# Block 1 attention by head pairs, with input units 4 to 9 as halves ahead of its steps, the first output unit begun inside, and the K/V state transfers on SyncE

## The chip, the cores and the metric

The program runs on one core of one Trainium2 chip. The metric is the device time of one execution in microseconds. Engines are named as in the profile: PE (TensorE matmul, with PEld for its weight loads), DVE (VectorE), ACT (ScalarE), POOL (GpSimd), SP (SyncE, which only issues transfers here).

## The reference, cut to what matters

Two decoder layers are computed for a prompt of 512 tokens and for 8 sample tokens, together 520 columns of width 1024. Layer 0 attends over selected keys; layer 1 (block 1) is sliding-window attention with 16 query heads, 2 key/value heads, a bias table and a learned sink per head. The change concerns layer 1's mixer:

```python
def mixer_b_prompt(x, w_in, w_out, sink, table):
    q, k, v = b_project(x, w_in)
    ...
    keys, vals = band(k), band(v)
    logits = jnp.einsum('bnqgrd,bnkgd->bngrqk', qb, keys).astype(jnp.float32) * ATTN_SCALE
    ...
    logits = jnp.where(mask[None, :, None, None], logits + bias[None, None], NEG)
    p = sink_softmax(logits, sink).astype(vals.dtype)
    out = jnp.einsum('bngrqk,bnkgd->bnqgrd', p, vals).reshape(B, S, N_HEADS * HEAD_DIM)
    return out @ w_out, k[:, S - wb:], v[:, S - wb:]
```

The sample tokens do the same over a window of 128 states per token (`state_win_k`, `state_win_v`), which are also returned, shifted by one and with the new key and value. Post-LayerNorm follows each mixer and each squared-ReLU MLP.

## The kernel before, in words

Activations stand transposed, features on partitions and the 520 tokens as columns, in two groups g of 260. Every weight matrix is cut into **units** of 128 output columns: 8 tiles k of 128x128. A unit arrives in WRAW (SP, `load_unit`), ACT copies it to a rounded high part (`high_part`, WHI), DVE makes the low part (`low_part`, WLO), and PE multiplies high by high, high by low and low by high: 3 products x 8 tiles x 2 groups = 48 matmuls of 260 columns into one pair of banks (`unit`, L576). Units alternate between slot 0 (banks 0 and 1) and slot 1 (banks 2 and 3). Half-units by `part` (L606) are used where a stage begins or ends.

Each engine has its own list of instructions in program order and waits on semaphores, so the order in which the source writes the work is the order of each queue. Semaphores that matter here: `unit_done` (PE, a unit is accumulated), `ev_act` (ACT, a unit is evicted to UQ), `hi_done` and `lo_dve` (weights are split), `qk_mm`, `smx`, `pexp`, `pnorm`, `pt_mm`, `pt_ev`, `o_mm`, `o_hi`, `o_lo` (the stations of an attention step), `win_in`, `vwin_in`, `vt_ev`, `qb_ready`, `outs` (transfers and sample operands).

Block 1 begins with ten input units: 0 is the key, 1 the value, 2 to 9 are the queries of eight head pairs. Units 0 to 3 are done as a quad while the LayerNorm before still delivers its columns (`first_quad`). Then PE does units 4 to 9, with the transposition of the values (L975) after unit 5, and only then the attention, `prompt_attention(turns_b, ...)`. After it come eight output units, the first four whole, the others in halves (`last_units`).

An attention **step** is one token block t of 128 queries with two head pairs p and p+1 (four pairs for t = 0, which sees one block of keys; the others see two). A step passes PE logits (L743), DVE bias and maximum (`softmax_in`, L1712 to L1725), ACT exponentials (`exps`, L1186), DVE normalisation (`normalise`, L1733 to L1737), PE transposes (`turn`, L756), ACT copy (`turned`, L1199), PE outputs (`output`, L770), ACT high part (`out_high`, L1206) and DVE low part (`out_low`, L1744). There are 14 steps in order of t. In its turn i PE does the logits of step i+2, the transposes of step i, the outputs of step i-1; ACT does turned(i), exps(i+2), out_high(i-1); DVE normalise(i), softmax_in(i+2), out_low(i-2). Logits have two pairs of banks (0, 1 and 2, 3), transposes banks 4 and 5, outputs 6 and 7. The sample's attention (`sample_b`) is put between the first steps, at turns -1 to 2.

The window states are loaded by POOL after the last unit of block 0 (KW by L555, VW by L556), POOL clears QB (L559) and places the eight new value rows (L562). ACT issues the four state outputs. LayerNorm's scale and shift of an even feature tile is L1582 on DVE, the low part of the new columns L1592.

## Time and profile before

| | us |
|---|---|
| median of three runs | 1273.05 (1267.76, 1275.14, 1273.05) |
| the profiled execution | 1270.1 |
| its span, first to last instruction | 1268.4 |
| PE busy | 1206.0 (95%) |
| DVE busy | 708.6 (56%) |
| ACT busy | 473.9 (37%) |
| mean granted clock of PE | 0.984 |

The profile is one execution. Busy shares are means over stages with different limits, so the views used here are those of a stretch: the table of windows gives busy time and PE's granted clock (1.00 is 2.4 GHz, 0.50 is 1.2 GHz) between two times, the timeline gives single instructions, the chain tells what released what. An idle time in brackets stands before an instruction, with what ended it.

### The profile page before, as it was taken

How to read it: one execution, taken by the hardware profiler on the slowest of the kernel's cores; microseconds unless marked ns; L12 is line 12 of the kernel's file. 1: busy time of each engine (PE TensorE's matmuls, PEld its weight loads, DVE VectorE, ACT ScalarE, POOL GpSimd, SP SyncE). 2: the span in 40 equal slices, each digit the busy share in tenths (PEclk: the TensorE clock that was granted, in tenths of full speed). 3: DMA queues.
4: the chain of work that ended last, by engine and by line, in shares of the span. 5: the costliest groups of instructions: out<-in, count | busy, mean ns of one | idle time of the engine just before them, and what ended most of it. 6: DMA issues, size and time to landing. Idle time of an engine off the chain costs nothing.

```text
span 1268.4 us, 25585 instructions
## 1 busy us (share of the span) xinstructions
PE 1206.0 (95%) x9574; PEld 1108.6 (87%) x9574; DVE 708.6 (56%) x1443; ACT 473.9 (37%) x865; POOL 94.8 (7%) x129
## 2 busy tenths in 40 slices
PE   8998979999999999999999897899999999999995
PEld 4958745589999999999999895599999999999995
DVE  2288989857843433433467627867633433433477
ACT  2342147744522331322334337834522322322332
POOL 4334300100040000000000210000000000000000
PEclk9999979999999999999999997999999999999998
DMA  6687570233122222222233221031222222222221
GB/s 202 192 282 242 182 240 16 75 111 103 48 91 92 96 86 97 86 93 89 93 110 114 50 93 48 1 101 67 67 84 100 83 100 83 98 84 98 84 84 68
DMA packets 62091, 131.04 MB, mean 103 GB/s; under 512 B 9739, under 2 KB 34483, under 8 KB 61890
## 3 DMA queue, kind: packets, MB, share of 16 engines
q1 hardware_dynamic: 44114, 112.94, 26.8%
q10 hardware_dynamic: 12096, 9.44, 2.4%
q0 software_dynamic: 5808, 7.67, 2.1%
q8 instruction: 48, 0.79, 0.3%
q14 instruction: 25, 0.20, 0.1%
HBM read 125.41 MB, written 9.79 MB: 107 GB/s over the span
## 4 chain that ended last, share of the span: by engine, by line
PE 72%; DVE 13%; issue 6%; POOLq 3%; ACT 2%; POOL 2%; SPq 1%; DMA 1%; ACTq 0%; DVEq 0%
PE PS L576 60%; PE PS L606 6%; DVE PB L1712 2%; DVE YA L1576 2%; PE PS L756 1%; PE PS L743 1%; DVE PB L1737 1%; SPq L379 1%; DVE YA L1563 1%; POOLq L370 1%; PE PS L770 1%; DVE X L1582 1%; DVE RSTD L1568 1%; POOL IK L392 1%; POOLq L390 1%
## 5 line engine op out<-in xcount | busy, mean ns | idle before, releaser
L1419 DVE TENSOR_TENSOR WLO<-WRAW,WHI 128x1024 fp32r<-128x1024 f32 x118 | 145.3, 1232 | 354.6 <-ACT WHI L1019 354.5
L1019 ACT ACTIVATE WHI<-WRAW 128x1024 fp32r<-128x1024 f32 x126 | 133.5, 1059 | 384.7 <-PE PS L576 363.0
L576 PE MATMUL PS<-XH,WHI 128*128 128x260 f32 x1344 | 273.4, 285 | 1.9 <-DVE XL L1744 1.6
L576 PE MATMUL PS<-XH,WLO 128*128 128x260 f32 x1344 | 270.7, 283 | 0.0
L576 PE MATMUL PS<-XL,WHI 128*128 128x260 f32 x1344 | 270.3, 283 | 0.0
L576 PEld LDWEIGHTS PS<-XH,WHI 128*128 128x128 f32 x1344 | 207.1, 188 | 7.9 <-issue 5.4
L576 PEld LDWEIGHTS PS<-XH,WLO 128*128 128x128 f32 x1344 | 207.1, 188 | 0.0
L576 PEld LDWEIGHTS PS<-XL,WHI 128*128 128x128 f32 x1344 | 206.7, 188 | 0.0
L576 PE MATMUL PS<-HH,WHI 128*128 128x260 f32 x896 | 181.4, 283 | 0.2 <-DVE HL L1443 0.2
L576 PE MATMUL PS<-HH,WLO 128*128 128x260 f32 x896 | 180.6, 283 | 0.0
L576 PE MATMUL PS<-HL,WHI 128*128 128x260 f32 x896 | 180.3, 283 | 0.0
L576 PEld LDWEIGHTS PS<-HH,WHI 128*128 128x128 f32 x896 | 138.2, 188 | 0.8 <-DVE HL L1443 0.4
L576 PEld LDWEIGHTS PS<-HH,WLO 128*128 128x128 f32 x896 | 138.1, 188 | 0.0
L576 PEld LDWEIGHTS PS<-HL,WHI 128*128 128x128 f32 x896 | 137.8, 188 | 0.0
L1030 ACT ACTIVATE HH<-S 128x520 f32 (+1 forms) x64 | 40.9, 640 | 105.2 <-DVE S L1438 105.2
L1443 DVE TENSOR_TENSOR HL<-S,HH 128x520 f32 (+1 forms) x64 | 45.3, 707 | 58.3 <-ACT HH L1030 58.3
L1186 ACT ACTIVATE PB<-PB,NMX 128x256 f32<-128x256 f32 (+3 forms) x128 | 64.9, 510 | 4.0 <-DVE NMX L1725 4.0
L756 PEld LDWEIGHTS PS<-CST,PB 128*128 128x128 f32 x272 | 30.9, 147 | 34.3 <-DVE PB L1737 31.5
L1712 DVE CUSTOM_DVE_ANT_0 PB<-PS,BT 128x256 f32<-128x256 f32 (+3 forms) x128 | 49.0, 437 | 14.3 <-PE PS L743 14.0
L756 PE MATMUL PS<-CST,PB 128*128 128x128 f32 x272 | 39.6, 290 | 15.3 <-DVE PB L1737 15.3
L1438 DVE TENSOR_TENSOR S<-RL,PS 128x520 f32<-128x520 f32 x64 | 44.6, 696 | 8.4 <-DVE WLO L1419 3.2
L1199 ACT ACTIVATE PTB<-PS 128x1024 f32<-128x1024 f32 (+1 forms) x36 | 35.2, 977 | 29.8 <-PE PS L756 29.8
(269 smaller groups left out, 1706.3 us busy)
## 6 DMA issues: line engine op xcount, KB each, us to landing
WRAW<-wall SPq DMA_DIRECT2D x168, 512.0 KB, 3.2
bias_skewed<-bias_seq SPq DMA_DIRECT2D x4, 1280.0 KB, 17.9
X<-xT SPq DMA_DIRECT2D x4, 520.0 KB, 6.5
X<-xT SPq DMA_DIRECT2D x1, 2080.0 KB, 11.4
yT<-X SPq DMA_DIRECT2D x8, 260.0 KB
KVB<-cacheK SPq DMA_DIRECT2D x16, 128.0 KB, 2.8
KVX<-cacheK SPq DMA_DIRECT2D x16, 128.0 KB, 3.0
KVB<-cacheK POOLq DMA_DIRECT2D x16, 128.0 KB, 6.8
```

The costliest lines, as they stand in the source:

```text
L576: mm = pe.matmul(PS[:, 2 * slot + g, 0:TG], w[:, slot, k, :], x[:, k, TG * g:TG * g + TG], start=(k == 0 and w is WHI and x is hi), stop=( ...
L606: mm = pe.matmul(PS[:, bank, 0:TG], w[:, k, :], x[:, k, TG * g:TG * g + TG], start=(k == 0 and parts == (hi, lo) and x is hi), stop=(k == ...
L756: mm = pe.transpose(PSF[:, 2048 + o:2048 + o + P], PB[:, i % 3, o:o + P], ident)
L1019: nc.scalar.activation(WHI[:, slot], WRAW[:, slot], ACT.Copy).then_inc(hi_done, 1)
L1030: nc.scalar.activation(HH[:, bass.ds(m, 1), :], S32[:].rearrange("p (o t) -> p o t", o=1), ACT.Copy).then_inc(hh_done, 1)
L1186: ins = nc.scalar.activation(x, x, ACT.Exp, bias=NMX[:, i % 3, j:j + 1], accum_out=SM[:, i % 3, j:j + 1])
L1199: nc.scalar.activation(PTB[:, i % 2, :].rearrange("p (e w) -> p e w", e=2)[:, :, 0:w], PS[:, 4:6, 0:w], ACT.Copy).then_inc(pt_ev, 1)
L1419: V.tensor_tensor(WLO[:, slot], WRAW[:, slot], WHI[:, slot].bitcast(F32), ALU.subtract).then_inc(lo_dve, 1)
L1438: V.tensor_tensor(S32[:].rearrange("p (g t) -> p g t", g=2), RL[:].rearrange("p (g t) -> p g t", g=2), src, ALU.mult).then_inc(ev_dve, 1)
L1443: V.tensor_tensor(HL[:, m, :], S32[:].rearrange("p (o t) -> p o t", o=1), HH[:, m, :].bitcast(F32), ALU.subtract).then_inc(hl_done, 1)
L1576: V.tensor_tensor(y, y, r, ALU.mult).then_inc(scaled, 1)
L1712: ins = V.tensor_tensor_reduce(out=PB[:, i % 3, at:at + w], in0=PSF[:, lg:lg + w], in1=add, scale=1.0, scalar=TAKEN, op0=ALU.add, op1=ALU.max,
```

## The change

- `Turns` can order steps by head pair: for two pairs p, p+1 all four token blocks, then the next two pairs. Block 1 so has 16 steps of two pairs; the four steps of t = 0 have half the columns of the others. Probabilities and their transposes get tiles of their own, and the attention's output goes to HH and HL in place of XH and XL.
- The logits of block 1 use banks 2 and 3 alone; each step waits for the maxima of the step before (`smx`) and for its queries' eviction (`ev_act`). Banks 0 and 1 take the input units: before the logits of step j (0 to 11) PE does a half unit, four tiles of unit 4 + j // 2 (`input_tiles`). ACT evicts a unit at the head of an odd turn (`query_evict`) and splits a weight behind the exponentials (`next_high`); DVE makes the low parts in even turns (`next_low`).
- The sample's attention moves from turns -1 to 2 to turns 8 to 13, DVE clears its operand.
- At turns 14 and 15 PE does 18 matmuls of the first output unit (group 0, tiles 0 to 5), the other 30 after the last step (`first_output`).
- KW and VW are loaded by SP after the quad, no longer by POOL before it; the value rows and the four state outputs also go to SP, between its weight loads.

```diff
+    def __init__(self, blocks, n0, pb, ptb, out_hi, out_lo, by_pair=False):
         self.steps = []
-        for t in range(QT):
-            lo, hi = blocks(t)
-            pairs = 512 // ((hi - lo) * P)
-            self.steps += [(t, p, pairs, lo, hi) for p in range(0, PAIRS, pairs)]
+        if by_pair:
+            self.steps = [(t, p, 2) + blocks(t) for p in range(0, PAIRS, 2) for t in range(QT)]
+        else:
+            for t in range(QT):
+                lo, hi = blocks(t)
+                pairs = 512 // ((hi - lo) * P)
+                self.steps += [(t, p, pairs, lo, hi) for p in range(0, PAIRS, pairs)]
         self.N = len(self.steps)
-        self.n0 = 0
+        self.n0, self.by_pair = n0, by_pair
+        self.pb, self.ptb = pb, ptb
+        self.out_hi, self.out_lo = out_hi, out_lo
...
+        return 1024 if self.by_pair else 1024 * (i % 2)
...
-        KW = place("KW", [P, DB, 129], at=hw + 6304)
+        KW = BT[:, 0:DB, 0:129]
+        PBB = place("PBB", [P, 2, 1024], at=0)
...
+        turns_b = Turns(lambda t: (max(t - 1, 0), t + 1), turns_a.N, (PBB[:, 0], PBB[:, 1], PBC[:]),
+                        (PTBB[:], PTBC[:]), HH, HL, by_pair=True)
...
+            with sp.Fori(POOL_LO[1] // 2 + 1, B_IN // 2 + 4) as i:
+                later_units(i)
...
+            sp.wait_ge(unit_done, B_IN + 4)
+            sp.dma_start(KW[:, :, 0:P], io["swk"]).then_inc(win_in, 16)
+            sp.dma_start(VW[0:P - 1, :, :], io["swv"][:, 1:P, :].rearrange("b k d -> k b d")
+                         ).then_inc(win_in, 16)
+            sp.wait_ge(vt_ev, 5)
+            sp.dma_start(io["wkT"], UQ[:, 4, SEQ - P:SEQ]).then_inc(outs, 16)
+            sp.dma_start(io["wv"], NAT[:, QT - 1, 0:P]).then_inc(outs, 16)
+            later_units(B_IN // 2 + 4)
+            for b in range(DB):
+                sp.dma_start(VW[P - 1:P, b, :], NAT[b:b + 1, 4, 0:P]).then_inc(vwin_in, 16)
+            later_units(B_OUT // 2)
+            later_units(B_OUT // 2 + 1)
+            sp.wait_ge(win_in, 32)
+            sp.wait_ge(qb_ready, 3)
+            sp.dma_start(io["wksT"], KW[:, :, 1:P + 1]).then_inc(outs, 16)
+            sp.wait_ge(vwin_in, 16 * DB)
+            sp.dma_start(io["wvs"], VW[:]).then_inc(outs, 16)
+            with sp.Fori(B_OUT // 2 + 2, U_END // 2) as i:
...
-            pool.wait_ge(unit_done, B_IN)
-            pool.dma_start(KW[:, :, 0:P], io["swk"]).then_inc(win_in, 16)
-            pool.dma_start(VW[0:P - 1, :, :],
-                           io["swv"][:, 1:P, :].rearrange("b k d -> k b d")
-                           ).then_inc(win_in, 16)
-            nc.gpsimd.memset(QB[:, 0:DB * 144], 0.0).then_inc(z_qb, 1)
-            pool.wait_ge(vt_ev, 5)
-            for b in range(DB):
-                pool.dma_start(VW[P - 1:P, b, :], NAT[b:b + 1, 4, 0:P]
-                               ).then_inc(vwin_in, 16)
...
+                if first:
+                    first()
+                for j in range(1 if first else 0, 4):
...
-                    if i >= 2:
+                    if ahead:
+                        ahead(i)
+                    if tn.by_pair:
+                        pe.wait_ge(ev_act, A_OUT + 4 + p)
+                        if i >= 1:
+                            pe.wait_ge(smx, n0 + i)
+                    elif i >= 2:
...
+            def input_tiles(j):
+                l, k0 = 4 + j // 2, j % 2 * 4
+                if j == 2:
+                    pe.wait_ge(vt_ev, 5)
+                if l >= 10:
+                    return
+                if j == 1:
+                    turn_values()
+                if k0 == 0:
+                    wait_lo(B_IN + l)
+                    pe.wait_ge(ev_act, A_OUT + l if l > 4 else A_OUT + 2)
+                for k in range(k0, k0 + 4):
+                    for w, parts in ((WHI, (XH, XL)), (WLO, (XH,))):
+                        for x in parts:
+                            for g in range(2):
+                                mm = pe.matmul(PS[:, g, 0:TG], w[:, l % 2, k, :],
+                                               x[:, k, TG * g:TG * g + TG],
+                                               start=(k == 0 and w is WHI and x is XH),
+                                               stop=(k == KT - 1 and w is WLO))
+                if k0:
+                    mm.then_inc(unit_done, 1)
...
+                if i == 14:
+                    wait_lo(B_OUT)
+                    pe.wait_ge(o_lo, turns_b.n0 + 8)
+                    for k in range(0, 4):
+                        part(0, 0, k, 0, HH, HL)
+                if i == 15:
+                    pe.wait_ge(o_lo, turns_b.n0 + 12)
+                    for k in range(4, 6):
+                        part(0, 0, k, 0, HH, HL)
+            def first_output():
+                pe.wait_ge(do_lo, 2)
+                for k in range(0, 6):
+                    part(1, 0, k, 1, HH, HL)
+                pe.wait_ge(o_lo, turns_b.n0 + turns_b.N)
+                for k in range(6, KT):
+                    part(0, 0, k, 0, HH, HL)
+                for k in range(6, KT):
+                    part(1, 0, k, 1, HH, HL, unit_done)
...
+                elif n == 2:
+                    act.wait_ge(outs, 16 * 9)
...
                 exps(0)
+                if evict:
+                    evict(1)
                 exps(1)
+                if split:
+                    split(1)
                 if between:
                     between(-1)
                 for i in range(tn.N + 1):
+                    if evict:
+                        evict(i + 2)
                     if i < tn.N:
                         turned(i)
                     if i + 2 < tn.N:
                         exps(i + 2)
+                    if split:
+                        split(i + 2)
                     if between:
...
+            def query_evict(j):
+                if j % 2 and j < 12:
+                    l = 4 + j // 2
+                    act.wait_ge(unit_done, B_IN + l + 1)
+                    nc.scalar.activation(UQ[:, 4 + l, :].rearrange("p (g t) -> p g t", g=2),
+                                         banks(0), ACT.Copy, scale=QSCALE).then_inc(ev_act, 1)
+            def next_high(j):
+                if j % 2 and j < 12:
+                    high_part(B_IN + 6 + j // 2, j // 2 % 2)
...
+            def next_low(j):
+                if j % 2 == 0 and j <= 12:
+                    low_part(B_IN + 5 + j // 2, (j // 2 + 1) % 2)
...
+                if i == 8:
+                    after(V.memset(QBB[:], 0.0))
+                    dve.wait_ge(win_in, 32)
+                    V.tensor_copy(KW[:, :, P:P + 1],
+                                  UQ[:, 4, SEQ:TOK].rearrange("p (b o) -> p b o", o=1))
+                if i == 9:
+                    dve.wait_ge(ev_act, A_OUT + 10)
+                    for e in range(2):
+                        r = slice(HD * e, HD * e + HD)
+                        ins = V.tensor_copy(qbv[r, :, 8 * e:8 * e + 8],
+                                            UQ[r, 6:14, SEQ:TOK].rearrange("p j b -> p b j"))
+                    ins.then_inc(qb_ready, 1)
...
```

The order on PE: each of these rows is a group of matmuls of one step of full width (UQ queries and keys, CST the identity, PB or PBB probabilities, PTB or PTBC their transposes, NAT values). Before, one turn:

```order
L743 MATMUL PS<-UQ 128x256 [waits smx]
L743 MATMUL PS<-UQ 128x256 x3
L756 MATMUL PS<-CST,PB 128x128 [waits pt_ev,pnorm]
L756 MATMUL PS<-CST,PB 128x128 x7
L770 MATMUL PS<-PTB,NAT 64x256 [waits o_lo,pt_ev]
L770 MATMUL PS<-PTB,NAT 64x256 x3
L743 MATMUL PS<-UQ 128x256 [waits smx]
L743 MATMUL PS<-UQ 128x256 x3
```

With the change, the end of a half unit, the logits, transposes and outputs of a turn, and the next half:

```order
L1019 MATMUL PS<-XH,WLO 128x260 x2
L779 MATMUL PS<-UQ 128x256 [waits smx,ev_act]
L779 MATMUL PS<-UQ 128x256 x3
L792 MATMUL PS<-CST,PBB 128x128 [waits pt_ev,pnorm]
L792 MATMUL PS<-CST,PBB 128x128 x7
L806 MATMUL PS<-PTBB,NAT 64x256 [waits o_lo,pt_ev]
L806 MATMUL PS<-PTBB,NAT 64x256 x3
L1019 MATMUL PS<-XH,WHI 128x260 [waits ev_act,lo_dve]
L1019 MATMUL PS<-XH,WHI 128x260
L1019 MATMUL PS<-XL,WHI 128x260 x2
L1019 MATMUL PS<-XH,WLO 128x260 x2
```

Twelve rows of unit matmuls now stand between the outputs of one turn and the logits of the next, and the logits wait for an eviction besides the maxima.

The order on POOL and SP around the state transfers (swk, swv are the states, WRAW raw weights; KW is now a part of BT). Before, the end of POOL's list:

```order
L550 TENSOR_TENSOR BT<-BT,CST 128x256 [waits ev_dve]
L550 TENSOR_TENSOR BT<-BT,CST 128x256 x15
L555 DMA KW<-swk 128x8x128 [waits unit_done]
L556 DMA VW<-swv 127x8x128
L559 MEMSET QB 128x1152
L562 DMA VW<-NAT 1x16x8 [waits vt_ev]
L562 DMA VW<-NAT 1x16x8 x7
```

With the change, SP's list behind the loop that loads the units up to 93:

```order
L528 DMA BT<-swk 128x8x128 [waits unit_done]
L529 DMA VW<-swv 127x8x128
L532 DMA wkT<-UQ 128x128 [waits vt_ev]
L533 DMA wv<-NAT 128x128
L448 DMA WRAW<-wall 128x1024 [waits lo_dve] x2
L536 DMA VW<-NAT 1x16x8 x8
L448 DMA WRAW<-wall 128x1024 [waits lo_dve] x4
L541 DMA wksT<-BT 1024x1x128 [waits qb_ready,win_in]
L543 DMA wvs<-VW 128x1024 [waits vwin_in]
L544 UNCONDITIONAL_BRANCH
```

The loads of the states are on SP now, between the weights of unit 7 and unit 8 of block 1, and the copies of the value rows between units 9 and the first output units.

The order on DVE in the turns 13 to 16 with the change (L2103 is the low part of the sample's output, L1809 `out_low`, L1802 `normalise`):

```order
L1787 TENSOR_TENSOR MX<-MX,SNK 128x4 [waits own]
L1788 TENSOR_TENSOR SKE<-SNK,MX 128x4 [waits own]
L1790 TENSOR_SCALAR NMX<-MX 128x4
L2103 TENSOR_TENSOR HL<-PS,HH 64x8x8 [waits do_hi]
L2103 TENSOR_TENSOR HL<-PS,HH 64x8x8
L1809 TENSOR_TENSOR HL<-PS,HH 128x2x128 [waits o_hi]
L1798 TENSOR_TENSOR SM<-SM,SKE 128x4 [waits pexp]
L1799 RECIPROCAL SM<-SM 128x4 [waits own]
L1802 TENSOR_SCALAR PBC<-PBC,SM 128x256 [waits own]
L1802 TENSOR_SCALAR PBC<-PBC,SM 128x256 x3
L1809 TENSOR_TENSOR HL<-PS,HH 128x2x128 [waits o_hi]
```

The sample's low part, which waits for ACT, now stands ahead of the normalisation of the last two steps.

## Rows read from the trace of the kernel before

**Rows 1.** The page's first part: busy time, share of the span, instructions

```profile
PE 1206.0 (95%) x9574; PEld 1108.6 (87%) x9574; DVE 708.6 (56%) x1443; ACT 473.9 (37%) x865; POOL 94.8 (7%) x129
```

**Rows 2.** Table of windows: stretch, its length, busy us (instructions) per engine, PE's granted clock, DMA

```profile
721.20:756.30 35.10, 35.10 (x295) 35.04 (x293) 6.21 (x6) 9.23 (x17) 3.89 (x8) 1.00 0.29 93
756.30:825.85 69.55, 54.79 (x382) 36.40 (x380) 54.95 (x287) 54.02 (x179) 0.00 (x0) 0.90 0.07 24
825.85:831.60 5.75, 5.75 (x48) 5.75 (x49) 0.00 (x0) 0.00 (x0) 0.00 (x0) 1.00 0.00 0
...
796.00:816.00 20.00, 17.27 (x134) 11.24 (x130) 19.31 (x99) 18.58 (x64) 0.00 (x0) 1.00 0.01 2
```

**Rows 3.** Timeline, one attention step: start, length, engine, line, operation, count, [idle before]

```profile
795.41 1.14 PE L743 MATMUL PS<-UQ 64*128 64x256 f32 x8
...
796.87 0.42 DVE L1712 CUSTOM_DVE_ANT_0 PB<-PS,BT 128x256 f32<-128x256 f32 x1
...
797.01 1.09 PE L756 MATMUL PS<-CST,PB 128*128 128x128 f32 x8 [0.46 <-DVE PB L1737]
...
798.03 1.08 PE L770 MATMUL PS<-PTB,NAT 128*64 128x256 f32 x8
...
798.71 0.42 DVE L1744 TENSOR_TENSOR XL<-PS,XH 128x256 fp32r<-128x256 f32 x1
...
799.04 1.14 PE L743 MATMUL PS<-UQ 64*128 64x256 f32 x8
```

**Rows 4.** Timeline around POOL's load of VW

```profile
696.39 6.71 POOL L556 DMA_DIRECT2D VW<-swv  x1 [5.28 <-issue]
...
697.61 5.59 DVE L1582 TENSOR_SCALAR X<-YA,LNP 128x260 f32<-128x260 f32 x1
...
704.80 0.58 PE L606 MATMUL PS<-XH,WBT 128*128 128x260 f32 x1 [3.90 <-DVE XL L1592]
```

**Rows 5.** Line 1582 over the whole span: ns min/median/max, first and last start

```profile
L1582 DVE TENSOR_SCALAR X<-YA,LNP x32: 407/414/5589, 308.5 to 1265.2; 128x260 f32<-128x260 f32 x32
```

**Rows 6.** Chain that ended last, 709 to 757: start, length, engine, output, line, count

```profile
709.62 11.74 PE PS L606 x96
...
733.43 23.05 PE PS L576 x192
```

**Rows 7.** Instructions by line and form, 756 to 826: busy us, mean ns | idle before

```profile
L1186 ACT ACTIVATE PB<-PB,NMX 128x256 f32<-128x256 f32 x48 | 23.7, 497 | 0.0
...
L1199 ACT ACTIVATE PTB<-PS 128x1024 f32<-128x1024 f32 x14 | 14.3, 1024 | 9.3 <-PE PS L756 9.3
...
L1206 ACT ACTIVATE XH<-PS 128x256 fp32r<-128x256 f32 x12 | 4.4, 370 | 0.8 <-PE PS L770 0.8
...
L1725 DVE TENSOR_SCALAR NMX<-MX 128x4 f32<-128x4 f32 x12 | 1.9, 162 | 0.0
...
L1419 DVE TENSOR_TENSOR WLO<-WRAW,WHI 128x1024 fp32r<-128x1024 f32 x1 | 1.2, 1225 | 4.5 <-ACT WHI L1019 4.5
...
L1019 ACT ACTIVATE WHI<-WRAW 128x1024 fp32r<-128x1024 f32 x1 | 1.0, 1048 | 0.0
L1356 ACT ACTIVATE UQ<-PS 128x520 f32 x1 | 0.6, 605 | 4.2 <-PE PS L576 4.2
```

**Rows 8.** DMA issues by line, 680 to 830: count, KB each, median us to landing

```profile
KW<-swk POOLq DMA_DIRECT2D x1, 512.0 KB, 4.8
...
VW<-swv POOLq DMA_DIRECT2D x1, 508.0 KB, 37.9
```

**Rows 9.** Table of windows: PE idle stretches and what follows them

```profile
763.70:767.50 3.80, 0.00 (x0) 0.00 (x0) 2.98 (x19) 3.80 (x22) 0.00 (x0) 0.78 0.00 0
767.50:776.00 8.50, 8.00 (x29) 4.85 (x29) 7.39 (x41) 6.66 (x26) 0.00 (x0) 0.50 0.00 0
780.00:782.20 2.20, 0.00 (x0) 0.00 (x0) 0.44 (x2) 1.67 (x9) 0.00 (x0) 1.00 0.43 127
783.00:786.00 3.00, 3.00 (x12) 1.64 (x11) 1.62 (x6) 0.60 (x1) 0.00 (x0) 0.50 0.46 180
```

170 lines of the change are left out of this document (62 added, 108 removed).

## The prediction, made before the changed kernel was run

> **What bounds the kernel now.** The page's first part says TensorE is busy for 95% of the span [rows 1], so a gain has to come from stretches where it is not busy or not at full speed. The table of windows gives the stretches that the change touches [rows 2]: input units 4 to 9 (721.20 to 756.30, 35.10 us, PE busy throughout), block 1 attention (756.30 to 825.85, 69.55 us, PE busy 54.79 and granted 0.90 of its clock), first output unit (825.85 to 831.60, 5.75 us). Together 110.40 us. Inside attention the steady part shows the bound: in 796 to 816 DVE is busy 19.31 of 20 us, ACT 18.58 [rows 2]. One step there lasts 3.63 us, from the logits at 795.41 to those at 799.04 [rows 3]: DVE is done with a normalisation at 796.87, then does its four softmax inputs and the maxima (to 798.71, 1.84 us), then one low part (0.33). PE's three groups of eight records, logits, transposes and outputs, fill it only in pieces with a wait of 0.46 for DVE. The transposes start at 797.01 and the outputs at 798.03, so a group of eight costs PE 1.02 us with the gap behind it; I use 1.02 for all three kinds, whose records span 1.14, 1.09 and 1.08. In the input units, on the contrary, DVE has 6.21 us of work in 35.10 [rows 2]. The two stretches have opposite limits, and each leaves idle what the other needs.
>
> The second place is ahead of them. One DVE operation of line 1582 takes 5.59 us [rows 4]; of all 32 the median is 414 ns [rows 5]. It begins inside the issue of VW's load on POOL (696.39, 6.71 us long) and both end at 703.1. PE, which waits for the low half made after it, idles 3.90 us before 704.80 [rows 4].
>
> **The change, part by part.** *Transfers from POOL to SP.* KW's and VW's loads leave POOL, so nothing is issued beside line 1582. What goes is 5.59 - 0.41 = 5.18 us of the DVE chain that runs from there through the variance, the reciprocal and the first low part of group 1, on which the chain of waits lies until 709.62; there it goes over to PE, for 96 matmuls of the quad and then for the units [rows 6]. I take 5.2 us; bounds: 3.9 (the wait alone) and 5.6. From the row alone one could hold that the long operation has nothing to do with POOL and stays, which would make it 0. The Trainium skill ("SBUF — State Buffer", section "Who interferes with whom") says that a DVE tensor_scalar can need the port pair that it shares with GpSimd, and that the one that comes second is blocked until the other is done; by that rule the sum is 5.2. The memset of QB, 1,152 columns, moves to DVE (I bound it by 0 and by the weights' low part, 1,024 columns, 1.23 us [rows 7]) in step 8, where DVE has slack, see below: nothing. On SP the two loads stand behind the wait for the first quad of units and ahead of the weight loads of units 8 and 9 (the list of SP's order above), which wait anyway for the low part of unit 6, some 16 us later: nothing if the loads land in under that. On POOL KW landed in 4.8 us, VW in 37.9 [rows 8]; the first is nearest, since it is the same number of bytes. ACT's two small issues and its wait for the states also go to SP: nothing, ACT had slack there.
>
> *Steps 0 to 11 with a half unit each.* A half unit is 24 matmuls; 192 of them take 23.05 us on the chain [rows 6], so 0.120 each, 2.88 per half. PE's work in one full step becomes 2.88 + 3 x 1.02 = 5.94 us. DVE needs 3.63 plus half a low part (1.23 / 2 [rows 7]) = 4.25. ACT needs, per step, four exponentials (4 x 0.497) with about 0.4 for the last readout and the sink, a copy of 1.02, an out-high of 0.37 and half of a weight split (1.05) and of an eviction (0.61) [rows 7]: 4.6. So PE becomes the bound, and DVE's and ACT's work lies beside it. The steps of token block 0 have half the columns: I take 0.7 for their logits (eight records again) and 0.5 for their four transposes and four outputs. Until the logits of step 11 are issued PE does: units 288 x 0.120 = 34.6; value transposes 0.5 (five at about 0.11); logits 9 x 1.02 + 3 x 0.7 = 11.3; transposes of steps 0 to 8, 6 x 1.02 + 3 x 0.5 = 7.6; outputs of steps 0 to 7, 6 x 1.02 + 2 x 0.5 = 7.1; a gap of 0.1 before each half, 1.2. That is 62.3. At the start one wait is exposed: the second unit's accumulation needs banks 0 and 1 evicted, and ACT comes to that only after the value copies, the table load and the first exponentials; I take 1 us. Sum 63.3 us.
>
> The later evictions should be hidden: a unit ends with an odd half, behind which PE has the logits, transposes and outputs of that step, 3 us, before it needs the banks again, and ACT's order puts the eviction first in its turn.
>
> *The tail, steps 12 to 15.* No input unit is left, so DVE and ACT decide, with sample work between. From the end of step 11's logits (0) I add DVE's own pieces: softmax input 1.84 (1.4 for the half one), normalise 1.46 (1.25), low part of the output 0.33 [rows 3], weights 1.23. Softmax 11, query copies 0.45, out-low, normalise 10, softmax 12, weights: 6.7. Then it waits for the sample logits on PE (7.5), takes their maximum (four to five small operations of 0.16 or a little more [rows 7], 0.7): 8.2. Out-low, normalise 11, softmax 13, sample normalise (0.6), out-low, normalise 12, softmax 14, out-low, normalise 13, softmax 15: 19.5. Here it waits for the sample's high part, which ACT's order puts behind the exponentials of step 15; those begin at about 19.8, take 2.2, the high part 0.45: DVE goes on at 22.5, and normalise 14 is done at 24.8. From there PE is the bound: transposes 14 and 15, outputs 13, 14 and 15 (5 x 1.02), all 48 matmuls of the first output unit (5.75 [rows 2]): 35.7. All of that unit lies behind the wait, though 18 of its 48 matmuls cover the last evictions. PE idles about 4 us before 24.8. After the two idle stretches of attention, 3.80 and 2.20 us, the granted clock stood at 0.50, its 1.2 GHz level, for the 8.50 and 3.00 us shown [rows 9]. I take 3.4 us at half speed here, 1.7 lost; bounds 0 and 5. Tail 37.4.
>
> *Sum.* 63.3 + 37.4 = 100.7 against 110.4: 9.7 us saved, with the transfers 14.9. The profiled execution took 1270.1 us (span 1268.4); it becomes 1255.2. The median shown is 1273.05, 0.2% above that execution; my number is the saving off the median: **1258.2 us**. The stages behind are left as they were.
>
> **Rivals.** *A, ACT late with the evictions.* One bank pair serves all six units, so a late eviction stops PE. For it: ACT is 93% busy in the steady part [rows 2], and its odd turns carry exponentials, weight split and out-high (2.4 + 1.05 + 0.37). Against it: a pair of turns is 9.2 us of ACT work in 11.9 of PE's. If five evictions come 2 us late: +10, 1268.
>
> *B, weights behind the states.* If VW lands as late on SP's queue as on POOL's, at 37.9 us, after KW's 4.8, unit 8's weights, issued behind it, come about 13 us after ACT's turn for them, and ACT stands still with the exponentials behind: 1271. The Trainium skill ("DMA: Bandwidth & Descriptors", section "Queues, rings and completion order") supports the mechanism, descriptors of one ring being consumed in order. Against the size: 508 KB need not take eight times KW's landing once POOL's issue is out of it.
>
> *C, slower: the clock.* If the step's chain (logits, softmax, exponentials, normalise) does not fit and PE waits in each step as long as the 2.20 us before the second fall [rows 9], the clock may stay at half through the steps, as it did from 767.5 to 776.0 with PE busy 8.00 of 8.50. Then 5.94 becomes 11.9 a step; over 12 steps +63 less the lost overlap: about 1320, and already four such steps (+24) end above the time before. Against it: DVE and ACT need 1.3 us a step less than PE, and at 796 to 816, PE busy 17.27 of 20, the clock was 1.00.
>
> *D, no overlap.* With one logits buffer in place of two, logits could wait each time for the softmax before. PE then does its half in series with DVE's 3.63: 6.5 a step, +7: 1265.
>
> **How the numbers follow.** Forecast with its bounds (gaps of 0 instead of 0.16 behind 41 groups, -6; the clock in the tail, -1.7 or +3.3; the transfers, +1.3; some 3 us for DVE's and ACT's order) reaches from 1250 to 1264: 0.71. Better still 0.05, D 0.05, A 0.10, B 0.05, C 0.04. The range 1249 to 1267 leaves out B, C, the worse half of A and the best tail, 0.18. A measurement of this kernel tells 0.5%, 6.4 us, from no change; faster than 1266.7 are forecast, better, D and half of A: 0.86. C is the slower side, 0.04; the rest, 0.10, is the same.
>
> **What would show it.** Right: no operation of line 1582's kind over 0.5 us; units and steps 0 to 11 in about 63 us with PE's clock at 1.00 and hardly a wait above 0.5 us; one idle of some 4 us on PE near the end, behind the sample's low part; first output unit done 100 us after unit 4 began. Wrong: waits of PE for UQ's eviction at each unit (A), ACT idle for WRAW (B), clock at 0.50 inside the steps (C), PE waiting for the maxima (D); or the stage behind the first output unit longer than now.

## The result, and the profile after

| | before | after |
|---|---|---|
| median, us | 1273.09 (1267.76 to 1275.32, 6 runs) | 1260.88 (1260.31 to 1262.84, 6 runs) |
| ratio after/before, 95% interval | | 0.9913 [0.9897, 0.9930] |
| the profiled execution (span) | 1270.1 (1268.4) | 1260.9 (1259.1) |
| mean granted clock of PE | 0.984 | 0.985 |

The change saves 12.2 us; 14.9 were forecast, and the range held the time. Measured once more beside eleven runs of the kernel before (x10 below), it saves 9.5; the saving is known as 9 to 12 us. In the two executions shown the difference is 9.3, and the chain that ended last tells where it comes from. It has a run of 114 half-unit matmuls in which block 0's MLP ends, ahead of everything the change touches, and the same run at the end of block 1's output units, behind all of it. In the kernel before (start, length, engine, output, line, count):

```profile
665.11 13.70 PE PS L606 x114
...
850.03 13.69 PE PS L606 x114
```

and after, with the pieces between that the text needs:

```profile
667.60 13.70 PE PS L634 x114
...
718.79 2.87 PE PS L1019 x24
...
767.40 3.07 PE PS L1019 x24
770.47 1.07 PE PS L779 x8
771.54 1.02 PE PS L792 x8
772.56 1.01 PE PS L806 x8
...
781.01 1.03 DVE QBB L2083
...
808.80 1.97 PE PS L792 x8
810.77 2.60 PE PS L634 x12
...
818.77 3.79 PE PS L634 x30
...
840.69 13.69 PE PS L634 x114
```

Between the two runs lie 184.92 us before and 173.09 after: **11.83 us saved**. The execution after only reached the first of them 2.49 us later, in code that is the same in both. I use this distance as a ruler for all experiments, and split it where unit 4 begins: part *a*, LayerNorm and quad, was 56.25 and is 51.19 (721.36 - 665.11; 718.79 - 667.60); part *b*, units, steps and output units, was 128.67 and is 121.90. Each distance is that of one execution. Medians and ratios below are of the fast executions: one of x8's ten took 2348.61 us and is left out.

*The transfers.* The scale operation that took up to 5.59 us [rows 4, 5] is line 1647 now, in the view of that line:

```profile
L1647 DVE TENSOR_SCALAR X<-YA,LNP x32: 408/414/425, 311.0 to 1255.8; 128x260 f32<-128x260 f32 x32
```

None is held, and part *a* is 5.06 us shorter. Where the loads went is in the timeline of SP's queue (start, length of the issue, line, transfer):

```profile
719.51 0.52 SPq L529 DMA_DIRECT2D VW<-swv  x1
723.97 20.84 SPq L532 DMA_DIRECT2D wkT<-UQ  x1
...
745.33 0.90 SPq L448 DMA_DIRECT2D WRAW<-wall  x2
```

The issue behind VW's load takes 20.84 us, and the weights of unit 8 leave at 745.33. They take 4.5 us to land (the view of that issue); ACT begins to split them at 752.22, so some 2.4 us were left. The third line is the window of 735 to 740, in which VW is on its way: 21 GB/s, at a mean share of 0.07 of the 16 DMA engines.

```profile
WRAW<-wall SPq DMA_DIRECT2D x1, 512.0 KB, 4.5
...
752.22 1.04 ACT L1083 ACTIVATE WHI<-WRAW 128x1024 fp32r<-128x1024 f32 x1
...
735.00:740.00 5.00, 4.88 (x38) 3.77 (x38) 4.65 (x24) 3.92 (x14) 0.00 (x0) 1.00 0.07 21
```

*The stage.* The table of windows answers to [rows 2], cut at the logits of step 11, at the fall of the clock, at its rise, and at the end of the first output unit:

```profile
718.79:783.30 64.51, 63.63 (x505) 53.02 (x504) 40.49 (x193) 43.22 (x135) 0.00 (x0) 1.00 0.20 64
783.30:804.80 21.50, 17.20 (x135) 12.59 (x135) 18.35 (x95) 16.15 (x54) 0.00 (x0) 1.00 0.23 77
804.80:814.57 9.77, 6.56 (x30) 5.04 (x28) 3.98 (x16) 2.94 (x11) 0.00 (x0) 0.50 0.01 2
814.57:822.42 7.85, 7.85 (x65) 6.40 (x62) 1.27 (x3) 2.18 (x4) 0.00 (x0) 0.98 0.00 0
```

The columns are those of [rows 2]: length, busy time of PE, PEld, DVE, ACT and POOL, PE's granted clock, DMA. PE is busy for 63.63 of the first 64.51 us, all at full clock, while DVE and ACT do 40 and 43 us of work beside it: the overlap is there. A step is 3.07 + 1.07 + 1.02 + 1.01 = 6.17 us of PE in the chain above. From step 12 on the picture is that of [rows 3] again, DVE busy 18.35 of 21.50. PE's waits in the whole stretch (in all, times, longest):

```profile
PE PS L792 <- DVE PBC L1802: 3.7, 2, 3.2
PE PS L792 <- DVE PBB L1802: 3.4, 4, 1.4
PE PS L1019 <- ACT UQ L1438: 0.8, 1, 0.8
PE PS L779 <- DVE NMX L1790: 0.4, 2, 0.3
```

The longest, 3.2 us, is the one forecast in the tail (there as some 4). The timeline shows DVE standing 2.78 us for the sample's high part, and PE behind it for the normalisation of step 14:

```profile
806.38 0.46 DVE L2103 TENSOR_TENSOR HL<-PS,HH 64x64 fp32r<-64x64 f32 x2 [2.78 <-ACT HH L1461]
...
807.61 1.14 DVE L1802 TENSOR_SCALAR PBC<-PBC,SM 128x256 f32<-128x256 f32 x4
...
808.80 0.48 PE L792 MATMUL PS<-CST,PBC 128*128 128x128 f32 x1 [3.21 <-DVE PBC L1802]
```

### The profile page after: what moved, and what is told of

It is laid out like the page before. It is cut to its first block, busy times and chain, and to the rows that moved or that the text cites. A ratio compares the mean times of both kernels' runs of the same rounds, so it can differ in the third digit from the quotient of the medians.

```text
span 1259.1 us, 25585 instructions
## 1 busy us (share of the span) xinstructions
PE 1205.1 (96%) x9582; PEld 1109.9 (88%) x9582; DVE 709.0 (56%) x1456; ACT 475.1 (38%) x872; POOL 82.2 (7%) x118
## 4 chain that ended last, share of the span: by engine, by line
PE 72%; DVE 12%; issue 6%; POOLq 3%; ACT 2%; POOL 2%; SPq 1%; DMA 1%; DVEq 0%; ACTq 0%
PE PS L604 56%; PE PS L634 7%; PE PS L1019 2%; PE PS L792 2%; PE PS L779 2%; PE PS L806 2%; DVE YA L1641 2%; SPq L394 1%; DVE YA L1628 1%; POOLq L385 1%; DVE RSTD L1633 1%; POOL IK L407 1%; POOLq L405 1%; DMA KVX<-cacheV 1%; DVE X L1647 1%
## 5 line engine op out<-in xcount | busy, mean ns | idle before, releaser
L604 PE MATMUL PS<-XH,WHI 128*128 128x260 f32 x1184 | 242.3, 286 | 0.9 <-DVE XL L1809 0.7
L604 PE MATMUL PS<-XH,WLO 128*128 128x260 f32 x1184 | 239.9, 285 | 0.0
L604 PE MATMUL PS<-XL,WHI 128*128 128x260 f32 x1184 | 239.8, 284 | 0.0
L604 PEld LDWEIGHTS PS<-XH,WHI 128*128 128x128 f32 x1184 | 183.5, 190 | 6.4 <-issue 5.4
L604 PEld LDWEIGHTS PS<-XH,WLO 128*128 128x128 f32 x1184 | 184.1, 190 | 0.0
L604 PEld LDWEIGHTS PS<-XL,WHI 128*128 128x128 f32 x1184 | 183.6, 190 | 0.0
L634 PE MATMUL PS<-XH,WBT 128*128 128x260 f32 x192 | 38.5, 286 | 3.3 <-DVE XL L1657 3.3
L779 PE MATMUL PS<-UQ 64*128 64x256 f32 (+3 forms) x256 | 40.9, 421 | 0.4 <-DVE NMX L1790 0.4
L1091 ACT ACTIVATE RL<-PS 128x520 f32<-128x520 f32 x64 | 37.6, 588 | 1.6 <-PE PS L634 1.6
L634 PEld LDWEIGHTS PS<-XH,WBT 128*128 128x128 f32 x192 | 31.0, 189 | 5.1 <-DVE XL L1657 5.1
```

What stands on the lines that cost most here:

```text
L604: mm = pe.matmul(PS[:, 2 * slot + g, 0:TG], w[:, slot, k, :], x[:, k, TG * g:TG * g + TG], start=(k == 0 and w is WHI and x is hi), stop=( ...
L634: mm = pe.matmul(PS[:, bank, 0:TG], w[:, k, :], x[:, k, TG * g:TG * g + TG], start=(k == 0 and parts == (hi, lo) and x is hi), stop=(k == ...
L779: mm = pe.matmul(PSF[:, at:at + w], UQ[r, 6 + p + g, t * P:(t + 1) * P], UQ[r, ktile(p), lo * P:hi * P], start=not masked, stop=not masked ...
L1091: nc.scalar.activation(RL[:].rearrange("p (g t) -> p g t", g=2), src, ACT.Relu).then_inc(relu_done, 1)
```

## The experiments

All twelve on the ruler (us; part *b* against the kernel after in brackets), with the medians. Each ratio is to runs of the kernel before that were made beside the experiment; their medians lie between 1270.70 and 1271.90, so that the ratio and not the median is compared with the first two rows:

| run | what differs | part a | part b | median | ratio to before, interval |
|---|---|---|---|---|---|
| before | | 56.25 | 128.67 (+6.8) | 1273.09 | |
| after | | 51.19 | 121.90 | 1260.88 | 0.9913 [0.9897, 0.9930] |
| x1 | before, loads on SP | 51.19 | 141.61 (+19.7) | 1278.60 | 1.0056 [1.0033, 1.0080] |
| x2 | after, loads on POOL beside steps | 51.18 | 123.54 (+1.6) | 1259.82 | 0.9905 [0.9884, 0.9927] |
| x3 | after, sample's low part late | 51.19 | 117.02 (-4.9) | 1256.17 | 0.9879 [0.9858, 0.9899] |
| x4 | after, no first unit inside | 51.18 | 125.25 (+3.4) | 1263.14 | 0.9926 [0.9903, 0.9949] |
| x5 | after, units ahead of the steps | 51.18 | 151.10 (+29.2) | 1288.86 | 1.0134 [1.0108, 1.0161] |
| x6 | after, whole units | 51.19 | 140.09 (+18.2) | 1276.91 | 1.0043 [1.0029, 1.0057] |
| x7 | x3 with more moved | 51.18 | 118.18 (-3.7) | 1258.30 | 0.9895 [0.9874, 0.9917] |
| x8 | before, POOL's loads after the norm | 51.0 | 137.1 (+15.2) | 1273.64 | 1.0024 [1.0008, 1.0040] |
| x9 | x7 with the tail filled | 51.18 | 117.89 (-4.0) | 1258.94 | 0.9913 [0.9894, 0.9932] |
| x10 | after again | 51.19 | 123.77 (+1.9) | 1261.22 | 0.9930 [0.9912, 0.9947] |
| x11 | after, VW's load in the norm | 55.99 | 121.19 (-0.7) | 1261.01 | 0.9931 [0.9903, 0.9959] |
| x12 | x5, VW's load in the norm | 56.09 | 138.22 (+16.3) | 1277.53 | 1.0044 [1.0027, 1.0062] |

The rest of the span is the same within 0.2 us, but for its beginning: the first such run of 114, in block 0, starts between 285.88 (x11) and 292.31 (x7), though no kernel changes anything ahead of it. That spread of 6.4 us between executions is half of what the change saves. Part *b* varies too: the kernel after itself gave 121.90 and, as x10, 123.77. A difference under 2 us between two executions is read as none.

### The transfers: x1, x2, x8, x11

**x1**, the kernel before with the two loads alone on SP:

```diff
+            sp.wait_ge(unit_done, B_IN + 4)
+            sp.dma_start(KW[:, :, 0:P], io["swk"]).then_inc(win_in, 16)
+            sp.dma_start(VW[0:P - 1, :, :], io["swv"][:, 1:P, :].rearrange("b k d -> k b d")
+                         ).then_inc(win_in, 16)
```

> The kernel before with the loads of KW and VW alone moved to SyncE, behind the quad as in the change. Theory (POOL's issue holds the LayerNorm scale of DVE back): no operation of that line over 0.5 us, PE's wait of 3.90 us before the quad's columns gone but for some 0.8, median 5.1 us below that of before, about 1268. Rival 1 (the long operation has another cause, the gain came from the order of the units): the operation stays at 5.6 us, 1273. Rival 2 (the loads land too late on SP and hold up DVE's copy into KW ahead of the low parts of units 8 and 9): the operation is short, but PE waits for a low part in the input units, and the gain is under 3 us.

Part *a* gave its 5.06 us at once, and the kernel was slower by 0.6% all the same. Rival 2 came nearest, but its price was too low: DVE's copy into KW did wait, 16.7 us, and the weights too. The chain behind unit 4:

```profile
728.57 23.43 DMA WRAW<-wall
```

Unit 8's weights were asked for at 728.57 and landed 23.43 us later, behind VW on the same queue; PE waited 11.1 us for their low part. With the units in a row, at 5.76 us each, there is no time for that; with a step behind each half, two halves take 12.3 us, and there is. So the 5 us of the transfers are not a saving beside the overlap: in the two kernels with the units in a row that load VW on SP (this one and x5) the weights come late.

**x8**, the kernel before with POOL still issuing, but after the last low part of the norm:

```diff
-            pool.wait_ge(unit_done, B_IN)
+            pool.wait_ge(x_lo, 17)
```

and DVE's copy into KW behind the low parts of units 8 and 9.

> The kernel before with KW's and VW's loads still issued by POOL, but only once the last low part of the LayerNorm's columns is made, and DVE's copy into KW behind the low parts of units 8 and 9. Theory (what counts is that no LayerNorm scale runs beside the issue, not the engine that issues): no operation of that line over 0.5 us, 5.1 us faster than before, ratio 0.996. Rival 1 (VW, landing 37.9 us after its issue at about 717, holds up DVE's copies ahead of the attention): PE waits for the maxima at the first steps, gain under 3 us. Rival 2 (the gain needs SyncE): no gain.

Part *a* is short again with POOL issuing, so it is the place beside the LayerNorm that cost the time, not the engine. Rival 1 took the gain, by another wait than the maxima that it named: the chain holds VW's transfer,

```profile
717.71 45.11 DMA VW<-swv
```

and PE stands 8.2 us for the query copies that DVE makes behind it. In the layout before, neither of the two later places that were tried pays; the change frees the transfer also by putting the sample, which needs it, at step 8.

**x2**, the kernel after with POOL issuing both loads behind the quad:

```diff
-            sp.wait_ge(unit_done, B_IN + 4)
-            sp.dma_start(KW[:, :, 0:P], io["swk"]).then_inc(win_in, 16)
...
+            pool.wait_ge(unit_done, B_IN + 4)
+            pool.dma_start(KW[:, :, 0:P], io["swk"]).then_inc(win_in, 16)
...
```

> The kernel after with the loads of KW and VW issued by POOL again, at the same place behind the quad, so beside the first attention steps. Theory (a DVE tensor_scalar that begins inside POOL's issue is held to its end): one of the normalisations or negated maxima of steps 0 to 2, 0.1 to 0.4 us otherwise, takes 3 to 6.7 us, PE waits 2 to 5 us once, time 1263 to 1266 against 1260.9. Rival 1 (no such holding): all DVE operations as in after, 1261. Rival 2 (held, but DVE's slack of 1.3 to 1.9 us a step takes most of it): a long operation in the trace, PE's wait under 1.5 us, 1261 to 1262.

The timeline of DVE and POOL, at the first steps:

```profile
723.52 6.71 POOL L591 DMA_DIRECT2D VW<-swv  x1 [5.22 <-issue]
...
726.34 0.42 DVE L1778 CUSTOM_DVE_ANT_0 PBB<-PS,BT 128x256 f32<-128x256 f32 x1
...
727.00 0.16 DVE L1789 TENSOR_TENSOR SKE<-SNK,MX 128x4 f32<-128x4 f32 x1
727.08 3.12 DVE L1791 TENSOR_SCALAR NMX<-MX 128x4 f32<-128x4 f32 x1
727.15 3.05 DVE L1799 TENSOR_TENSOR SM<-SM,SKE 128x4 f32<-128x4 f32 x1
```

A second, unrelated tensor_scalar, of 0.16 us otherwise, starts inside the issue and ends with it (723.52 + 6.71 = 730.23; 727.08 + 3.12 = 730.20). The operations of other kinds just ahead of it, inside the same issue, ran at their usual length; the addition behind it (727.15) ended with it. PE's wait for the maxima is 1.2 us at most, and part *b* 1.6 longer, which is within the spread, so rival 2, slack that takes most of it, fits; the medians, 1259.82 against 1260.88, show no loss. Which engine issues is nearly indifferent here once the place is beside the steps.

**x11** undoes VW's part alone: POOL issues it beside the norm, KW stays on SP.

> The kernel after with VW's load alone issued by POOL at the place it had before, beside the LayerNorm ahead of block 1; KW's load stays on SyncE. Theory (the 5.07 us of the transfers come from the LayerNorm scale that POOL's issue holds): one operation of that line takes 5 us or more, PE waits about 3.9 us in the quad, time 5.1 us above after, 1265 to 1267. Rival (DVE or the overlap makes up for it later, as it did when POOL issued beside the steps): 1261 to 1262.

```profile
L1652 DVE TENSOR_SCALAR X<-YA,LNP x32: 407/414/4015, 306.4 to 1255.3; 128x260 f32<-128x260 f32 x32
```

One scale operation of 4.015 us is back, PE waits 3.9 us for the low part behind it, part *a* is 4.80 longer: the theory in the trace, but the operation is shorter than the 5 us expected. The median is 1261.01, as if nothing had been lost. The execution shown reached the ruler 4.6 us earlier than the one after, and five runs between 1260.25 and 1265.37 don't settle 4 us; part *b* came out 0.7 shorter. So the trace shows the operation held again and the time lost by the end of the quad; that the 5 us reach the end of the program is not shown by the times. SP's issue behind KW, 20.84 us long in the kernel after, is short here, where VW is not ahead of it:

```profile
724.21 0.35 SPq L531 DMA_DIRECT2D wkT<-UQ  x1
```

### The overlap: x5, x12, x6

**x5**, all input units ahead of the steps (in two bank pairs, evictions and splits too):

```diff
+            for j in range(12):
+                input_tiles(j)
+            pe.wait_ge(ev_act, A_OUT + 10)
             prompt_attention(turns_b, lambda p: 4,
...
-                             ahead=input_tiles)
```

> The kernel after with the overlap undone: input units 4 to 9 whole and ahead of the steps, in two bank pairs by turns, their evictions and weight splits ahead too; head-pair steps, first output unit inside and SyncE's transfers stay. Theory (the stage gains by PE doing units in the steps that DVE bounds): the stage goes back to 35.1 us of units and 9 full and 3 half steps at 3.63 and about 2.9 until the logits of step 11, 76.5 in place of 64.6, time 1271 to 1275, more if the weights of unit 8 stand behind VW on SyncE as in the kernel before with its loads moved (PE waited 11.1 us there, so up to 1284). Rival (the gain came from the order by head pairs and the first output unit inside): 1261 to 1265.

Worse than either: 1288.86. PE waited once for the weights behind VW, as in x1:

```profile
PE PS L1020 <- DVE WLO L1490: 10.2, 1, 10.2
```

**x12** takes that away, with VW as in x11, so that x11 and x12 differ in the overlap alone.

> The kernel of the experiment with the units ahead of the steps, with VW's load as in the run beside it, so that no weights stand behind VW: only the overlap differs between the two. Theory (the overlap is worth what DVE-bound steps and units cost in series): no wait of PE for the low part of unit 8 (10.2 us there), stage 13 us longer than with the overlap, time 1277 to 1281. Rival (the 28 us lost with the units ahead were mostly the late weights and the clock that fell behind that wait): 1268 to 1273.

The wait for the weights is gone; what remains of PE's waits behind the quad is the softmax's:

```profile
PE PS L783 <- DVE NMX L1801: 7.3, 8, 2.9
PE PS L796 <- DVE PBB L1813: 6.1, 6, 2.0
PE PS L796 <- DVE PBC L1813: 4.5, 3, 3.6
```

Part *b* is 17.0 us longer than in x11 (138.22 - 121.19), the medians 16.5 apart. So **the overlap is worth some 17 us**, and not 10: without it the new order, with all that comes with it (one logits buffer, the sample at turns 8 to 13), is slower than the old steps. By how much is less sure: 9.5 us in part *b* (138.22 against 128.67), 5.6 by the medians (1277.53 against 1271.12 of the kernel before beside it, interval 3.4 to 7.9, part *a* being the same); the execution of x12 that is shown is the longest of its ten. The logits then stand behind the maxima, for 7.3 us here against 0.4 after. The two together are the 7.5 us by which part *b* of x11 is shorter than that of the kernel before (6.8 in the kernel after). The weights behind VW are worth 12.9 in x5 (151.10 - 138.22) and 12.9 in x1 (141.61 - 128.67).

**x6**, a whole unit ahead of each even step:

```diff
-                l, k0 = 4 + j // 2, j % 2 * 4
+                l, k0 = 4 + j // 2, 0
...
+                if j % 2:
+                    return
...
-                for k in range(k0, k0 + 4):
+                for k in range(KT):
```

> The kernel after with whole units ahead of the even steps in place of halves ahead of every step. Theory (a half unit costs 3.07 us, not 2.88, because of the change from one kind of work to the other, and DVE and ACT still fit): six changes fewer, about 1 us faster, 1259 to 1260.5. Rival (the halves are needed: without a unit ahead of it an odd step waits for the softmax of the step before, 1.84 us and the copies of ACT, as the logits have one buffer): PE waits 1 to 2 us in each odd step, 1267 to 1273.

```profile
PE PS L792 <- DVE PBB L1803: 9.5, 7, 3.1
PE PS L792 <- DVE PBC L1803: 5.3, 2, 3.6
PE PS L779 <- DVE NMX L1791: 3.8, 5, 1.6
PE PS L1021 <- ACT UQ L1439: 2.5, 1, 2.5
```

The rival, and more than it: 1276.91. PE's waits are 21.1 us against 8.3 after, and the granted clock falls at more places (the unit at 731.90 takes 8.61 us, the sample's logits take 3.71 us, 2.00 in x3). How the 18 us divide between the waits and the clock is not shown. A whole unit took 5.95 us, 0.19 over the 5.76 of one among units (23.05 for four, [rows 6]); a half took 3.07, again 0.19 over its 2.88. Coming in from attention costs the 0.19 for 24 matmuls and for 48 alike, and six of those are not worth an uneven deal.

### The tail: x4, x3, x7, x9, x10

**x4** leaves the first output unit whole, behind the last step.

```diff
-                if i == 14:
...
-                    for k in range(0, 4):
-                        part(0, 0, k, 0, HH, HL)
...
-            last_units(2, B_OUT, HH, HL, 72, first=first_output)
+            last_units(2, B_OUT, HH, HL, 72)
```

> The kernel after without the 18 matmuls of the first output unit in turns 14 and 15 (all 48 behind the last step). Theory (18 matmuls cover the last evictions and nothing more, the rest lies behind the wait either way): the 18 move behind the last step, +2.2 us of PE work there (18 x 0.120), and some 0.5 us of waits for the last evictions, time 1262.5 to 1264. Rival 1 (they run while PE would have waited for nothing, in a stretch that PE bounds): within 0.6 us of after. Rival 2 (without them PE idles longer and the half clock lasts longer): more than 4 us slower.

The median fell in the theory's range, but the trace doesn't bear the theory out. From the transposes of step 14 to the whole output units the chain took 16.5 us (812.72 to 829.20), after 16.05 (808.80 to 824.85): the 18 matmuls are worth 0.4 us here, as in the kernel after 12 of them run at half clock (2.60). The other 3 us are a fall of the clock in steps 10 and 11, ahead of any matmul that was moved:

```profile
790.00:794.00 4.00, 4.00 (x18) 3.45 (x17) 1.53 (x4) 3.15 (x12) 0.00 (x0) 0.50 0.34 87
```

x10 below, the kernel after with the same fall, has a part *b* 1.5 us shorter than x4's. Runs between 1259.11 and 1266.54 leave the worth of this part between nothing and 3 us.

**x3**, the sample's low part on DVE at turn 15 in place of 13:

```diff
-                if i == 13:
+                if i == 15:
                     dve.wait_ge(do_hi, 2)
```

> The kernel after with the sample's low part on DVE two turns later (15 in place of 13), so the normalisation of step 14 does not stand behind the sample's high part of ACT. Theory 1 (PE's idle 3.2 us in the tail and the half clock behind it are both made by this wait): the idle before the transposes of step 14 falls under 1 us, the granted clock stays at 1.00 or falls for under 4 us, time 1255 to 1257. Theory 2 (the clock falls for the narrow matmuls of the sample, not for the idle): idle gone, but 0.50 again for about 10 us, time 1257 to 1259. Rival (the wait only moves, to the exponentials of step 14 or 15): idle of 2 us or more at another place, time 1260 to 1262.

The lowest median of all kernels, 1256.17, and part *b* 4.9 us shorter. The chain at the place:

```profile
805.28 1.95 PE PS L792 x8
```

The wait of 3.2 us is gone, the transposes of step 14 come 3.3 us earlier on the ruler. But the clock falls all the same, with PE busy and no wait of PE above 0.8 us since 796, and is back after 3.3 us in place of 9.8:

```profile
804.70:805.30 0.60, 0.60 (x5) 0.05 (x1) 0.50 (x2) 0.60 (x4) 0.00 (x0) 0.50 0.00 0
805.30:807.20 1.90, 1.90 (x9) 1.90 (x10) 0.56 (x3) 1.24 (x6) 0.00 (x0) 0.50 0.00 0
...
808.00:809.00 1.00, 1.00 (x11) 0.86 (x10) 0.84 (x4) 0.28 (x1) 0.00 (x0) 1.00 0.00 0
```

So theory 1 is right on the time, and wrong on what starts the half clock in these two executions. That the wait makes it last longer rests on the two alone; in x10 the clock fell inside that wait. Theory 2's narrow matmuls do stand ahead of the fall (the sample's 16 values, 802.6 to 804.3), but they stand in x7 too, where the clock stays at 1.00 from 798 to 814: they are not the cause by themselves.

**x7** adds to x3: the sample's operand cleared and its keys copied at turn 6, the second output unit's weights split behind the last step.

```diff
-                if i == 8:
+                if i == 6:
                     after(V.memset(QBB[:], 0.0))
...
-                if j % 2 == 0 and j <= 12:
+                if j % 2 == 0 and j <= 10:
...
+            low_part(B_OUT + 1, 1)
```

> The kernel after with the sample's low part two turns later, the sample's operand cleared and its keys copied in turn 6 in place of 8, and the split of the second output unit's weights (ACT 1.04, DVE 1.22) behind the last step in place of turns 9 and 10. Theory (from turn 8 on DVE's own work sets the tail, so 1.0 and 1.2 us less of it come off the end on top of the sample's 4.7): logits of step 12 onwards 2 us earlier, time 1253.5 to 1255 against 1256.2 with the sample's low part alone. Rival 1 (ACT or the chain of one step sets the tail): 1256 as before. Rival 2 (the weights split late hold up the second output unit): PE waits for its low part, 1257 or more.

No better than x3. DVE waited 4.47 us for the sample's logits (1.14 in x3), which here ran at half clock (16 of them 3.71 us, 2.00 in x3). As x10 shows, such a fall comes and goes in one and the same kernel, so this execution doesn't tell what the moved work is worth:

```profile
795.34 0.29 DVE L2027 TENSOR_REDUCE DST<-PS 128x1 f32<-128x128 f32 x1 [4.47 <-PE PS L1033]
```

**x9** then moved the sample one turn later and the first unit's 18 matmuls to turns 11, 12 and 14.

```diff
+                if i in (11, 12):
...
+                    for k in range(2 * i - 22, 2 * i - 20):
+                        part(0, 0, k, 0, HH, HL)
```

> The kernel of the experiment with the tail moved, and besides the sample's stations one turn later (its maximum on DVE in turn 11, its values on PE in turn 14) and the first output unit's first 18 matmuls in turns 11, 12 and 14 in place of 14 and 15. Theory (from turn 8 on DVE sets the pace and PE has gaps of 0.4 to 0.9 us a turn; work of PE that depends on nothing there fits into them): 1.4 us of matmuls leave the end, DVE no longer waits for the sample's logits (4.47 us there), first output unit ends 108 to 110 us after the quad's chain begins, against 110.6 with the sample's low part alone and 115.4 after; time 1252.5 to 1255. Rival (the fall of the granted clock in the DVE-bound steps, not the order, sets the tail, and comes at another place whatever is moved): 1256 to 1259.

A miss: 1258.94, part *b* 117.89. The transposes of step 14 come as late on the ruler as in x3, with a wait of 1.8 us of PE ahead of them, and behind them the sample's values (1.89) now stand where 12 matmuls stood. In this execution filling PE's gaps did not shorten the stretch; the ratios of x3, x7 and x9 overlap, so their times don't rank the three.

**x10** is the kernel after once more.

> The kernel after, unchanged, on the same chip as the experiment beside it. Both theories: 1260 to 1263, ratio to before 0.990 to 0.993; in the trace, whether the granted clock falls once in the tail (at about 805 us in the execution shown) or also in steps 10 to 12, as it did at about 790 us without the first unit inside.

1261.22, 1258.09 to 1265.29, beside a median of 1270.70 for the kernel before. Its execution shows the fall in steps 10 to 12 that the first one did not have. The windows, here and then in the execution after, shifted by 2.2 us so that the same work lies in them:

```profile
782.00:786.00 4.00, 2.30 (x20) 1.52 (x21) 3.82 (x21) 2.96 (x10) 0.00 (x0) 1.00 0.01 2
786.00:792.00 6.00, 6.00 (x26) 5.44 (x26) 2.31 (x12) 3.98 (x14) 0.00 (x0) 0.51 0.42 124
```

```profile
784.20:788.20 4.00, 2.30 (x21) 1.52 (x21) 3.82 (x21) 2.99 (x11) 0.00 (x0) 1.00 0.01 2
788.20:794.20 6.00, 5.55 (x42) 4.17 (x42) 4.65 (x23) 4.75 (x17) 0.00 (x0) 1.00 0.39 123
```

PE was busy for the same 2.30 of 4.00 us, and the clock fell in one execution and not in the other. By the transposes of step 14 this execution is 2.9 us behind the first (809.53 - 665.44 = 144.09 on the ruler, 808.80 - 667.60 = 141.20), as x4's is (144.10); by the end of part *b* 1.9 of it are left, as the half clock of its tail is shorter, some 6.8 us. That second fall begins inside the wait here:

```profile
807.00:809.50 2.50, 0.00 (x0) 0.00 (x0) 2.29 (x10) 0.45 (x2) 0.00 (x0) 0.50 0.00 0
...
809.53 1.97 PE L792 MATMUL PS<-CST,PBC 128*128 128x128 f32 x8 [3.64 <-DVE PBC L1802]
```

So the differences of 2 to 3 us between x4, x7, x9 and x10 can't be laid to their edits.

## Why the prediction was right, and where its sizes were off

- **Transfers, 5.2 forecast, 5.06 measured.** From the row alone 0 was possible too; x1, x2, x8 and x11 show a tensor_scalar held when it starts inside the issue (the scale operation 4.015 us in x11, another one 3.12 for 0.16 in x2), and the scale operation at most 0.43 us long away from it. Before, it ended at 703.20, 0.1 us after the issue, which I read as the same time. The runs agree with the rule that I weighed (the Trainium skill, "SBUF — State Buffer", section "Who interferes with whom"), by which the sum was 5.2. What I took for free was the place on SP, "nothing if the loads land in under that", some 16 us. They did not: VW held the queue until 744.85, 25 us after its issue. It cost nothing for another reason, that ACT came to unit 8's weights only at 752.22. Rival B's mechanism was real and missed by some 2.4 us, so that this term came out at nothing was luck; in x1 and x5 it cost 12.9. The Trainium skill ("DMA: Bandwidth & Descriptors", section "Queues, rings and completion order") has the descriptors of one ring consumed in order, and the trace of x1 agrees: behind VW the weights landed 23.43 us after their issue. The size that I weighed against B, that as many bytes as KW's should not take eight times as long, was wrong on SP too: 25 us.
- **Units and steps 0 to 11, 63.3 forecast, 64.5 measured** (718.79 to 783.30). PE was the bound, ACT and DVE fitted until step 8, the evictions hid but for the one at the start (0.8; forecast 1.0). The term too small was the half unit, 2.88 plus a gap of 0.1; it takes 3.07. x12 shows what I had not priced apart: the new order costs 6 to 9.5 and the overlap returns 17.
- **Tail, 37.4 forecast, 39.1 measured** (783.30 to 822.42). The chain came as laid out: softmax 15 done at 20.3 (forecast 19.5), DVE on again at 23.1 (22.5), normalise 14 at 25.4 (24.8). The first lag comes from a term put at nothing: clearing the sample's operand in step 8, where DVE was to have slack, takes 1.03 us on the chain (781.01), and DVE begins softmax 11 at 784.02, 0.7 us after its logits. The mis-sized term is the clock, "3.4 us at half speed here, 1.7 lost"; no row of the kernel before has 3.4 (there it was 8.50 and 3.00). PE worked some 5.8 us at half, from 808.80 to 814.57, and lost about 2.9 (8 transposes 1.97, 12 matmuls 2.60, four outputs part of 1.76). I had put the fall behind the idle; it stood before it, at 804.8 (inside it in x10).
- **Sum.** 1.2 and 1.7 in these two terms and 0.1 in the transfers are the 3.0 us between the forecast 14.9 and the 11.83 of the ruler. The 12.2 between the medians is that and the spread of the runs.
- **Rivals.** A: waits for evictions 0.8 in all. C: the clock was 1.00 up to the logits of step 11. D: the maxima cost 0.4, though x12 shows 7.3 without a half unit ahead of each step, so the rival's mechanism is what the halves cover. B: above. None of them set the time.

What stays open: why the granted clock falls near steps 10 to 12 in some executions and not in others, what makes VW's load slow, and what the first output unit inside is worth (0 to 3 us).

## What to carry to other kernels

When two stages with opposite limits are merged, price the new order and the overlap apart: here one cost 6 to 9.5 us and the other gave 17, and dealing the work unevenly (whole units) gave all of that back. A transfer that is moved has to be followed to what is queued behind it; the same load was free in one schedule and cost 12.9 us in another. Differences below the spread between executions are read between two marks in the trace that enclose the change, not from the medians, and from more than one execution: even there one kernel differed by 1.9 us from itself.

## What the runs showed of the hardware that was not expected

- VW's load, 508 KB, held SP's queue some 25 us and the issue behind it 20.84 us (0.35 without VW ahead, x11), while KW's, 512 KB, landed in 4.8 us from POOL [rows 8]. From POOL VW took 37.9 [rows 8] and, on the chain of x8, 45.11: slow from either. On SP it moved at 21 GB/s with the 16 DMA engines busy for a mean share of 0.07 (735 to 740), about what one busy engine of 16 makes (0.06), against 0.69 and 244 GB/s when the next weights came (745 to 750). VW's load has 127 rows and KW's 128; that it runs on one engine, and that this is why, is not shown.
- While POOL issued that load, DVE's tensor_scalar was held to the end of the issue (3.12 us for one of 0.16), the additions and the custom operation ahead of it were not, and the addition behind it ended with it (727.15, 3.05 us).
- The clock fell to its 1.2 GHz level with PE busy and waits of at most 0.8 us since 796 (x3), and fell or stayed in the same kernel on the same work (x10 and after). It stood at half for 3.3 us without a wait (x3), and with a wait of 3.2 and 3.6 us for 9.8 (after) and 6.8 (x10).
- A group of unit matmuls that follows attention's costs 0.19 us more than the same among themselves, both for 24 and for 48 (x6).
